# A hybrid decoder step on eight cores: another slot order and split distance in the last token steps, prompt pairs turned one unit later

**Profile.** One profiled execution on the slowest core, in us unless ns is written; L12 is line 12 of the kernel. 1 busy time (PEld: TensorE's weight loads), 2 busy tenths in 40 slices (PEclk: granted clock), 3 DMA queues, 4 the chain that ended last, 5 costly groups with the idle time before them and its releaser, 6 DMA issues.

```text
span 1139.8 us, 15625 instructions; the slowest of 8 cores (1127.5 to 1139.8 us)
## 1 busy us (share of the span) xinstructions
PE 1041.2 (91%) x5978; PEld 699.7 (61%) x5978; DVE 795.9 (70%) x1005; ACT 625.5 (55%) x777; POOL 303.5 (27%) x507
## 2 busy tenths in 40 slices
PE   6989999957877799997989899899999999999998
PEld 4879999957843377874665455454455445444444
DVE  6976678634475665554555698788788878778776
ACT  6533334223335654453456577776676777666665
POOL 2680444004598888801223000000000000000000
PEclk9999999968968999998979999999999999999999
DMA  9554213011365556875889999999999999999997
GB/s 286 180 187 148 75 57 94 1 38 66 105 228 158 193 179 202 276 232 193 258 269 323 331 336 329 337 331 326 344 326 330 340 329 340 329 328 342 326 327 246
DMA packets 79769, 274.79 MB, mean 241 GB/s; under 512 B 10172, under 2 KB 10340, under 8 KB 78988
## 3 DMA queue, kind: packets, MB, share of 16 engines
q1 hardware_dynamic: 74384, 255.59, 68.2%
q0 software_dynamic: 5168, 17.94, 4.8%
q10 hardware_dynamic: 144, 0.28, 0.1%
HBM read 272.59 MB, written 1.18 MB: 240 GB/s over the span
## 4 chain that ended last, share of the span: by engine, by line
PE 49%; DMA 27%; DVE 13%; ACT 6%; issue 3%; SPq 0%; ACTq 0%; DVEq 0%
DMA w_raw<-w_up 14%; PE ps L510 14%; DMA w_raw<-w_down 8%; DVE w_lo L486 7%; PE ps L500 7%; PE ps L496 6%; PE ps L497 6%; ACT w_hi L471 4%; PE ps L1475 2%; DMA w_raw<-w_br_att 1%; PE ps L1293 1%; PE ps L1476 1%; PE ps L1480 1%; PE ps L1498 1%; PE ps L1496 1%
## 5 line engine op out<-in xcount | busy, mean ns | idle before, releaser
L486 DVE TENSOR_TENSOR w_lo<-w_raw,w_hi 128x1024 fp32r<-128x1024 f32 x464 | 572.7, 1247 | 245.3 <-ACT w_hi L471 240.6
L471 ACT ACTIVATE w_hi<-w_raw 128x1024 fp32r<-128x1024 f32 x464 | 488.3, 1060 | 390.2 <-PE ps L510 99.8
L496 PE MATMUL ps<-w_hi,x_hi 128*68 128x512 f32 x352 | 140.2, 398 | 4.3 <-ACT w_hi L471 3.9
L497 PE MATMUL ps<-w_hi,x_lo 128*68 128x512 f32 x352 | 138.6, 394 | 0.0
L510 PE MATMUL ps<-xn_hi,w_hi 128*128 128x258 f32 x512 | 113.5, 305 | 9.6 <-ACT xn_hi L935 9.6
L500 PE MATMUL ps<-w_lo,x_hi 128*68 128x512 f32 x352 | 114.7, 407 | 5.6 <-DVE w_lo L486 1.5
L510 PE MATMUL ps<-xn_lo,w_hi 128*128 128x258 f32 x512 | 109.6, 298 | 0.5 <-DVE xn_lo L1813 0.5
L510 PEld LDWEIGHTS ps<-xn_hi,w_hi 128*128 128x128 f32 x512 | 86.6, 205 | 12.7 <-issue 10.4
L510 PEld LDWEIGHTS ps<-xn_lo,w_hi 128*128 128x128 f32 x512 | 85.5, 204 | 1.3 <-DVE xn_lo L1813 1.3
L500 PEld LDWEIGHTS ps<-w_lo,x_hi 128*68 128x68 f32 x352 | 41.3, 138 | 61.0 <-DVE w_lo L486 47.7
L496 PEld LDWEIGHTS ps<-w_hi,x_hi 128*68 128x68 f32 x352 | 48.5, 138 | 48.2 <-ACT w_hi L471 17.1
(11 more groups left out here) (400 smaller groups left out, 1511.5 us busy)
## 6 DMA issues: line engine op xcount, KB each, us to landing
w_raw<-w_up SPq DMA_DIRECT2D x176, 512.0 KB, 12.3
w_raw<-w_down SPq DMA_DIRECT2D x88, 512.0 KB, 12.6
w_raw<-w_gate SPq DMA_DIRECT2D x64, 512.0 KB, 4.9
w_raw<-w_kvu SPq DMA_DIRECT2D x48, 512.0 KB, 4.7
w_raw<-w_out SPq DMA_DIRECT2D x32, 512.0 KB, 8.9
w_raw<-w_q SPq DMA_DIRECT2D x16, 512.0 KB, 4.8
w_raw<-w_br_ssm SPq DMA_DIRECT2D x16, 512.0 KB, 8.8
w_raw<-w_br_att SPq DMA_DIRECT2D x16, 512.0 KB, 8.9
```

Source lines behind the costliest of these rows:

```text
L471: act.activation(w_hi[hi_slot[n]][:, :], w_raw[s][:, :], ACT.Copy).then_inc(s_hi, 1)
L486: eng.tensor_tensor(w_lo[s][:, :], w_raw[s][:, :], w_hi[hi_slot[n]][:, :].bitcast(F32), ALU.subtract)\
L496: pe.matmul(out, hi(KU * j + kt), whi[:, cols], start=j == 0 and kt == 0, stop=False)
L497: pe.matmul(out, lo(KU * j + kt), whi[:, cols], start=False, stop=False)
```

**Timings so far.**

| | before |
|---|---|
| time, median of 3 (range) | 1137.93 us (1135.12 to 1138.73) |
| profiled execution: its time | 1141.83 us |
| profiled execution: span of the slowest core | 1139.8 us |
| TensorE busy | 1041.2 us (91%) |
| VectorE busy | 795.9 us (70%) |
| ScalarE busy | 625.5 us (55%) |
| loaded and stored | 274.79 MB, mean 241 GB/s |
| window steps 24 to 26 | about 221 to 277 us |
| TensorE idle before the spread of c (L1443), on VectorE | 6.2 us |
| VectorE busy from 320 to 332 us | 11.8 of 12 us |
| prompt pairs | about 336 to 390 us |

**Reference program.**

```python
def trunk_layer(x, h0_re, h0_im, attn_fn, ...):
    u, q, k, v, logf, gate_ssm, gate_att = project_inputs(x, norm_mix_g, w_in, b_f, q_norm_g, k_norm_g)
    y_ssm, h_re, h_im = s5_branch(u, h0_re, h0_im, ...)
    y_att = attn_fn(q, k, v, logf)
    merged = (jax.nn.sigmoid(gate_ssm) * (y_ssm @ w_br_ssm)
              + jax.nn.sigmoid(gate_att) * (y_att @ w_br_att))
    x = x + merged @ w_out
    xn = rms_norm(x, norm_ffn_g)
    x = x + (jax.nn.silu(xn @ w_ffn_gate) * (xn @ w_ffn_up)) @ w_ffn_down
    return x, k, v, logf, h_re, h_im

def fox_prompt(q, k, v, logf):            # for each block of queries
    s = q @ k.T * scale + c[:, None] - c[None, :]      # c: running sum of logf
    p = softmax(where(causal, s, NEG_INF))
    return p @ v
...
```

**Change tried.** From window step 19 to step 29 the splits of ScalarE and VectorE are asked for only up to the unit two steps ahead (`step_ahead`), not up to four ahead. The last five window units and the gate units behind them take the raw slots in another order: unit 43 gets slot 3 (last held by unit 35), where it had slot 0 (last held by unit 40). The spread of c moves from gate unit 4 to 6, the four prompt pairs start at gate unit 7 (was 5), and each is turned four gate units behind its scores (was three). The first x unit comes behind 27 gate units (was 26). The decayed forget values are written one unit earlier, the sign of c_t is changed two units later.

```diff
-A_GATES = 26
+A_GATES = 27
...
+def step_ahead(m, last):
+
+    return min(last, u_win(m + 2)) if NEAR_STEP <= m < N_WIN * UW - 2 else last
+
+
+def pair_at(k, after):
+
+    pr, at_k = divmod(k - PAIR_STEP - after, PAIR_EACH)
+    return pr if at_k == 0 and 0 <= pr < HEADS // 2 else None
...
-RAW_SLOTS = (0, 1, 2, 3, 4, 5, 6, 7), (0, 1, 2, 3), (1, 2, 3, 0, 10, 11, 12, 13, 8, 9)
+RAW_SLOTS = (0, 1, 2, 3, 4, 5, 6, 7), (3, 0, 1, 2), (0, 1, 2, 3, 10, 11, 12, 13, 8, 9)
...
-B_STEP, C_AT, C_SIGN_AT = 24, 8, 22
+B_STEP, C_AT, C_SIGN_AT = 24, 8, 24
...
-CQ_STEP = 4
+CQ_STEP = 6
+NEAR_STEP = 19
...
-PAIR_STEP, PAIR_EACH = 5, 4
+PAIR_STEP, PAIR_EACH, PAIR_TURN = 7, 4, 4
...
-                hi_to(act, ahead[u_win(m)])
+                hi_to(act, step_ahead(m, ahead[u_win(m)]))
...
-                if at_k == 3 and 0 <= pr < 4:
+                pr = pair_at(k, PAIR_TURN)
+                if pr is not None:
                     act.wait_ge(s_ppt, pr + 1)
...
-                    pr, at_k = divmod(k - PAIR_STEP, PAIR_EACH)
-                    if at_k == 0 and 0 <= pr < 4:
+                    pr = pair_at(k, PAIR_TURN)
+                    if pr is not None:
+                        prompt_turn(pr)
+                    pr = pair_at(k, 0)
+                    if pr is not None:
                         prompt_scores(pr)
-                    if at_k == 3 and 0 <= pr < 4:
-                        prompt_turn(pr)
...
-                lo_to(eng, ahead[u_win(m)])
+                lo_to(eng, step_ahead(m, ahead[u_win(m)]))
...
-                gr, at_i = divmod(i - DEC_STEP + 1, 4)
+                gr, at_i = divmod(i - DEC_STEP + 2, 4)
```

More of the change, by code:

```diff
@@ L1107, in _ @@
                     key_root(HEADS - 1)
-                pr, at_k = divmod(k - PAIR_STEP, PAIR_EACH)
-                if at_k == 1 and 0 <= pr < 4:
+                pr = pair_at(k, 1)
+                if pr is not None:
                     e = pr % 2
@@ L2064, in _ @@
                                     [:, :, 0:1]).then_inc(s_cqc, 1)
-                pr, at_k = divmod(k - PAIR_STEP, PAIR_EACH)
-                e = pr % 2
-                if at_k == 0 and 0 <= pr < 4:
+                pr = pair_at(k, 0)
+                if pr is not None:
+                    e = pr % 2
                     eng.wait_ge(s_cqc, 1)
@@ L2076, in _ @@
                     eng.sem_inc(s_pm, 1)
-                if at_k == 2 and 0 <= pr < 4:
+                pr = pair_at(k, 2)
+                if pr is not None:
+                    e = pr % 2
                     eng.wait_ge(s_pe, pr + 1)
```

**Effect.** The edit saved 3.8% of the run time.

| | before | after |
|---|---|---|
| time, median | 1138.33 us | 1095.76 us |
| range of the runs | 1135.12 to 1140.24 us | 1094.07 to 1116.04 us |
| ratio to before, 95% interval | | 0.9624 (0.9592 to 0.9656) |
| profiled execution: its time | 1141.83 us | 1096.90 us |
| profiled execution: span of the slowest core | 1139.8 us | 1094.9 us |

The kernel became 42.6 us faster. The 1116.04 us is an execution in which one die ran at a lower clock; the ratios, here and in the experiments, leave such executions out, while the medians hold all of them.

A forecast was written before the change was run, and what follows sets the result against it. The prediction took the chain through TensorE as the bound in the changed stretch, and a weight stream at 333 GB/s later. Its terms, 19.2 + 4 + 4 + 1 - 2, gave about 26 us: 1112 us, 8 in 10 between 1103 and 1126.

The forecast's parts named there:

- Three waits, 19.2 us together, go: Last window steps and first gate units: TensorE's idle times of 5.5, 6.9 and 6.8 us were all expected to go.
- The new slot order and the shorter distance remove them: Window steps: unit 43 takes a long-free slot, and two steps ahead ScalarE asks only for landed units; 19.2 us together.
- The clock gives back 4 of an estimated 6 us: Products behind the window waits: 48 took 7.99 us against 5.77 undisturbed; 6 us for three steps, perhaps 4 back.
- Splitting only two units ahead leaves VectorE too little cushion: minus 2 us, and at worst a slower kernel: VectorE's long builds of powers: minus 2 us; at worst 3 us stalls in some eight steps, 1143 us; slower 0.04.
- Turning the prompt pairs later hides 4 us, moving the spread of c (the running sum of the forget values) 1 us: Gate units: some 4 of the pairs' 11.8 us wait hidden; 1 us of the c spread's 6.2, VectorE being full.
- Nothing more: Whole kernel: the sum held only waits, clock, pairs, c spread and cushion, about 26 us, without an x and value term.
- The gain of the early stages is passed on to the end: Later stretch, a weight stream at 333 GB/s: it starts when the ring begins to turn, so an earlier start carries through.

**Why the prediction was wrong in its size.**

The whole change made the kernel 42.6 us faster, 1138.33 to 1095.76 us. **The main cause is that TensorE no longer waits, in the last window steps, for small copies that ScalarE does behind the split of a weight unit (a block of 512 KB) whose raw slot has only just come free.** The second is a shorter stage of x and value products, by 12.2 us. With the window parts alone (the new slot order and the split two steps ahead) the kernel was 27.3 us faster than the one before on the same chip, and the window stage took 70.8 us instead of 98.0; without them, with all the rest of the change, it was 15.1 us faster.

The prediction was 26 us faster, 1112 us, with 8 chances in 10 for 1103 to 1126. The direction and the mechanism of the window steps were right; the gain of the clock was sized too small, and the stage of the x and value products was left out. Its steps:

- *Three waits, 19.2 us together, go.* Right. On the mean of the cores they were 17.9 us, and all went. The load was followed by the split and only then by the copies, in program order. By the Trainium skill (TensorE: Matmul & The Clock Gate, Architectural detail) ScalarE's queue is strictly first in, first out; the trace agrees: on core 7 the splits start at 230.9, 247.9 and 266.1 us and the copies behind them at 232.0, 248.8 and 267.2.
- *The new slot order and the shorter distance remove them.* The prediction counted the two as one mechanism and did not ask what each is worth. They are two cures of one wait: the slot order alone gave 24.9 us, the shorter distance alone 25.3 us, both together 27.3 us. With the old order weight unit 43 was loaded into the slot of unit 40 and was asked for in step 23, when unit 40 was not yet multiplied (that is step 24); a slot that is free removes the wait, and so does asking only in step 25.
- *The clock gives back 4 of an estimated 6 us.* This is the first step that failed: a term that was too small. The window stage became 27.9 us shorter, of which 17.9 us had been waits, so 10.0 us came from products that ran at full clock. The estimate had counted the 48 large products of three steps alone (on core 7: 7.99, 7.25 and 8.41 us against 5.8, so 6.2 us). The small products directly behind each wait were slower too: 1.07 for 0.44, 1.87 and 1.94 for 0.84, 1.83 for 0.93 and 0.56 for 0.12 us make another 4.1 us. Twice the time, as at half clock, would be 3.2 of these; what the other 0.9 is, no run here shows. And there was no reason to count only four of six, since nothing else held TensorE there: the granted clock was 1.00 throughout afterwards, and the half clock fell from 25.6 us to none.
- *Splitting only two units ahead leaves VectorE too little cushion: minus 2 us, and at worst a slower kernel.* Wrong. With the shorter distance alone TensorE had no wait in these steps; every group of 48 products took 5.8 to 5.9 us.
- *Turning the prompt pairs later hides 4 us, moving the spread of c (the running sum of the forget values) 1 us.* Near in sum, by two misses that offset each other, which is luck. TensorE's wait for the probabilities of the pairs fell by 6.9 us (12.7 to 5.8 on the mean of the cores). The wait ahead of the c spread did not fall but was 1.3 us longer (7.5 to 8.8; single cores lay between 6.2 and 8.8 before, 7.5 and 9.9 after). From the end of the windows to the first x product the kernel gained 4.8 us, with one gate unit (1.4 us) more in that stretch. The moves of the pairs and of c were not run apart.
- *Nothing more.* This is the larger failure, and the one that took the time out of the range: a term that is missing from the sum. The stage from the first x product to the last value product became 12.2 us shorter (182.0 to 169.8), and the prediction had no term for it, though the diff moves two things that it holds: 27 gate units instead of 26, and the decayed forget values one unit earlier. Alone the first made this stage 8.6 us shorter and the kernel 8.5 us faster by its ratio, the second 4.8 and 4.2 us. Of the stage's 12.2 us, one gate unit that left it is 1.4, idle time of TensorE 4.6 (12.2 to 7.6 us behind the first x product), and the rest, about 6.2, is again the clock: half clock fell from 17.5 to 4.3 us, and half of that difference is 6.6. An estimate without these 12.2 us is 1107 us (1138.3 less 27.9 and 4.8, plus 1.5 at the end), inside the range.
- *The gain of the early stages is passed on to the end.* Right: from the last value product to the end the kernel took 558.0 us, before 556.5; of 44.9 us that had been gained until then 43.4 arrived.

The sum with the terms as measured is 27.9 for the window stage, 4.8 up to the first x product and 12.2 for the x and value stage, less 1.5 at the end: 43.4 us, the difference of the mean spans.

How a wait of TensorE brings half clock is best seen on core 1 of the kernel before, around the wait of 3.3 us for the decayed values. Columns: stretch, its length, busy us of TensorE, its weight loads, VectorE, ScalarE and GpSimd (instructions in brackets), the granted clock, DMA share, GB/s.

```profile
495.00:505.00 10.00, 10.00 (x80) 8.97 (x79) 5.06 (x5) 3.56 (x4) 0.00 (x0) 1.00 0.85 266
505.00:512.00 7.00, 3.65 (x19) 2.36 (x19) 4.74 (x5) 3.43 (x4) 0.00 (x0) 0.87 0.69 217
512.00:520.00 8.00, 8.00 (x38) 5.47 (x37) 0.04 (x1) 0.00 (x0) 0.97 (x1) 0.69 0.20 68
```

TensorE idles for half of seven microseconds, the clock falls to half during the wait (at 510.1 us, until 517.0), and then TensorE is busy without a pause for eight microseconds, with the clock at 0.69 on their mean. The same products, of one size, follow each other at 0.43 us while the clock is at half and at 0.23 us when it is back:

```profile
515.06 0.63 PE L1475 MATMUL ps<-pt_hi,w_hi 128*128 128x512 f32 x1
515.49 0.63 PE L1476 MATMUL ps<-pt_lo,w_hi 128*128 128x512 f32 x1
...
518.02 0.40 PE L1476 MATMUL ps<-pt_lo,w_hi 128*128 128x512 f32 x1
518.25 0.39 PE L1475 MATMUL ps<-pt_hi,w_hi 128*128 128x512 f32 x1
```

A busy share alone shows nothing of that. By the Trainium skill (TensorE: Matmul & The Clock Gate, HAM oscillation — how this bites in real kernels) a wait between bursts leaves the next burst at 1.2 instead of 2.4 GHz, and the loss is half of the throttled time. By that rule an estimate for the window stage is 12.8 us (half of 25.6); the trace agrees in kind, with 10.0 us measured. Of the 25.6 us, 8.0 fell into the waits themselves, where no product ran; half of the other 17.6 is 8.8 us.

What stays open: why the one gate unit more also shortened the wait for the decayed values by 1.3 us. It was read from the trace and not tried by itself; nor was the sign of c_t, which moved two units and shows in no wait. And of the 15.1 us that the rest of the change gave, no run separates the part of the pairs from that of the c spread.

**What to carry to other kernels.**

When an engine that splits or converts weights also does small work for others in the same program order, look at what its next split asks for: if that unit's slot comes free only by a product that has not run yet when the small work is due, the copies wait for a load whose data nobody needs yet. Either order the slots so that the oldest free one is taken, or ask later; one of the two is enough. Price a wait of TensorE with the half clock behind it, small products included (here 17.9 us of waits cost 27.9), and read the waits of every stage that the diff has a line in.

**What the runs showed of the hardware.**

- In the window stage each microsecond of waiting cost 1.56 us (27.9 for 17.9).
- Small changes of a wait can move the clock much: with the decayed values one unit earlier two waits shrank by 1.2 and 0.6 us on core 7, and the half clock of the stage fell by 6.8 us on the mean of the cores.
- After the waits were gone all eight cores held a granted clock of 1.00 from 200 to 280 us with TensorE busy for 78.1 to 79.8 of the 80 us.
